# The turns of the parts of five engine programs in a two-layer decoder trunk, laid out anew

**Profiler page.** One profiled execution on the slowest core, in us unless ns is written; L12 is line 12 of the kernel. 1 busy time (PEld: TensorE's weight loads), 2 busy tenths in 40 slices (PEclk: granted clock), 3 DMA queues, 4 the chain that ended last, 5 costly groups with the idle time before them and its releaser, 6 DMA issues.

```text
span 1905.7 us, 33330 instructions; the slowest of 8 cores (1887.8 to 1905.7 us)
## 1 busy us (share of the span) xinstructions
PE 1788.1 (94%) x10037; PEld 823.4 (43%) x10037; DVE 1370.0 (72%) x2059; ACT 1156.2 (61%) x1812; POOL 202.4 (11%) x428
## 2 busy tenths in 40 slices
PE   5787899998999999999899999999999999999999
PEld 2333444444434444444443444444444434443444
DVE  6798678997888664877687866477848765774552
ACT  4688567767767554664758756456547655774330
POOL 1232112221001210101100111101100000000000
PEclk9899999999999999999899999999999999999999
DMA  9999889998627867554477899947642533342445
GB/s 204 196 213 214 206 216 227 216 243 200 159 92 145 144 115 197 177 196 165 93 196 190 187 217 226 246 161 207 198 149 101 166 105 122 136 152 94 134 159 166
DMA packets 97741, 330.25 MB, mean 173 GB/s; under 512 B 11616, under 2 KB 14688, under 8 KB 97568
## 3 DMA queue, kind: packets, MB, share of 16 engines
q1 hardware_dynamic: 75680, 248.76, 41.2%
q0 software_dynamic: 21888, 79.37, 26.2%
HBM read 341.32 MB, written 66.13 MB: 214 GB/s over the span
## 4 chain that ended last, share of the span: by engine, by line
PE 67%; DMA 15%; DVE 6%; ACT 5%; issue 5%; POOL 1%; SPq 0%; DVEq 0%; ACTq 0%; POOLq 0%
PE ps_ps L728 38%; PE ps_ps L938 13%; DMA sb_ring_fw<-w 5%; PE ps_ps L894 5%; DMA w<-sb_ring_fw 5%; PE ps_ps L1067 3%; DMA sb_ring_mw<-w 2%; DMA w<-sb_ring_mw 2%; PE ps_ps L1042 1%; DVE sb_maccw L1596 1%; PE ps_ps L850 1%; PE ps_ps L1024 1%; PE ps_ps L723 1%; PE ps_ps L1045 1%; PE ps_ps L1028 1%
## 5 line engine op out<-in xcount | busy, mean ns | idle before, releaser
L728 PE MATMUL ps_ps<-sb_hF,sb_ring_fw 128*128 128x512 bf16 x2464 | 554.4, 379 | 8.2 <-DMA sb_ring_fw<-w 3.6
L728 PE MATMUL ps_ps<-sb_hM,sb_ring_mw 128*128 128x512 bf16 x1536 | 362.4, 384 | 19.4 <-DVE sb_faccw L1596 9.6
L728 PEld LDWEIGHTS ps_ps<-sb_hF,sb_ring_fw 128*128 128x128 bf16 x2464 | 235.7, 98 | 295.0 <-issue 24.3
L938 PE MATMUL ps_ps<-sb_ring_fw,sb_uF 128*128 128x512 bf16 x1408 | 319.1, 380 | 6.8 <-DMA sb_ring_fw<-w 6.8
L1715 DVE SCALAR_TENSOR_TENSOR sb_faccw<-ps_ps,sb_cst,sb_faccw 128x512 f32<-128x512 f32 x352 | 259.3, 748 | 91.4 <-ACT sb_faccw L1333 75.1
L1596 DVE SCALAR_TENSOR_TENSOR sb_maccw<-ps_ps,sb_cst,sb_maccw 128x512 f32<-128x512 f32 x336 | 247.7, 747 | 33.5 <-ACT sb_maccw L1166 19.1
L728 PEld LDWEIGHTS ps_ps<-sb_hM,sb_ring_mw 128*128 128x128 bf16 x1536 | 144.7, 99 | 198.9 <-issue 49.5
L1333 ACT ACTIVATE sb_faccw<-ps_ps,sb_cst 128x512 f32<-128x512 f32 x176 | 134.9, 773 | 135.2 <-PE ps_ps L728 132.2
L938 PEld LDWEIGHTS ps_ps<-sb_ring_fw,sb_uF 128*128 128x128 bf16 x1408 | 134.2, 98 | 172.3 <-issue 21.7
L1729 DVE TENSOR_TENSOR sb_uF<-sb_uF,ps_ps 128x512 bf16<-128x512 bf16 x176 | 117.3, 681 | 38.9 <-PE ps_ps L728 36.4
L1346 ACT ACTIVATE sb_uF<-sb_faccw 128x512 bf16<-128x512 f32 x176 | 99.7, 620 | 40.6 <-DVE sb_faccw L1715 40.2
(11 more groups left out here) (266 smaller groups left out, 2450.7 us busy)
## 6 DMA issues: line engine op xcount, KB each, us to landing
sb_ring_fw<-w SPq DMA_DIRECT2D x165, 512.0 KB, 4.3
sb_ring_fw<-w POOLq DMA_DIRECT2D x119, 512.0 KB, 10.3
sb_ring_mw<-w SPq DMA_DIRECT2D x116, 512.0 KB, 6.9
w<-sb_ring_fw SPq DMA_DIRECT2D x76, 512.0 KB, 10.9
sb_ring_mw<-w POOLq DMA_DIRECT2D x32, 512.0 KB, 12.2
w<-sb_ring_mw SPq DMA_DIRECT2D x32, 512.0 KB, 10.5
sb_Er<-er_scr SPq DMA_DIRECT2D x28, 512.0 KB, 8.9
sb_xR<-x SPq DMA_DIRECT2D x16, 512.0 KB, 7.5
```

Source lines behind the costliest of these rows:

```text
L728: last = e.matmul(ps[:, bk, :], w[:, kc, :], src[:, kc, :], start=(kc == 0), stop=(kc == 7))
L938: mm = e.matmul(ps[:, bk, :], uF[:, k, t * 128:(t + 1) * 128], w[:, m % 4, :], start=(k == 0), stop=(k == NFC - 1))
```

**Timings so far.**

| | before |
|---|---|
| time, median of 3 runs | 1906.41 us (1904.96 to 1906.56) |
| profiled execution, span of the slowest core | 1905.7 us |
| TensorE busy | 1788.1 us (94%) |
| VectorE busy | 1370.0 us (72%) |
| ScalarE busy | 1156.2 us (61%) |
| GpSimd busy | 202.4 us (11%) |
| HBM read, written | 341.32 MB, 66.13 MB |

**Computes.**

```python
# layer 1: Mamba-2 mixer (8 groups, 4 heads each, chunked scan), then ConvFFN
x = x + mamba2_mixer(rms_norm(x, a_norm), ...)   # in-proj -> causal conv -> SiLU -> scan -> gated group norm -> out-proj
x = x + conv_ffn(x, ...)                         # (silu(causal conv(h @ w_gate)) * (h @ w_val)) @ w_down, 2816 wide
# shared K/V, layer 2: sliding-window (128) grouped attention with sinks, then ConvFFN
k, v = split(rms_norm(x, kv_norm) @ w_kv + b_kv); k = rotary(rms_norm(k, k_norm))
q = rotary(rms_norm(rms_norm(x, b_norm) @ w_q + b_q, q_norm))
x = x + attention(q, k, v, sinks) @ w_o + b_o
x = x + conv_ffn(x, ...)
```

**Patch.** The five strings are replaced by other arrangements of the same letters; each letter stands as often as before, and each part's own steps keep their order. Nothing else differs. The beginning of each string, the removed lines ahead of the added ones:

```diff
@@ -198,61 +198,61 @@
 ORDER = {
     "PE": """
-iiiiiiiiiisiiiiiisssiiiisisssiissssssissssssisisssiiisissiisssissiiisssssisissiiiissssssiiissiiissssssiissiiissssssossoo
-sosooooiooiiooioooifofiffisfffsiifffffiiisisffsisffsiffsififsfsisisfsifsfsisffffiisfsisffsisffsiisffsiffsiisisfsfsfisisf
-fsifffsisisisfsffisisfsiffsiisisffsisfsfsisfffffisisisisffsffsiisfsffisisfsfsffnssfnssnnaaaaaaasaaaaaiaasioaoaaaaaoaaaao
...
+iiiiiiiiiiiiisisisissiiissisiisssssisssissisisissssiisissisississiiissssssiisisiiisssssiisissiiisssssiisissiissssssssoos
+oosooooioioiooiooiofofififsfffisfffififisiisffsisffsfifisfiffssisifsisfsfsisffffiisfsisfisfsfisisfsffiffsiisifsfsisfsisf
+fsffiisfsisfsisfisfisfsfifsisisisfsfffsifsisfifsfisfisisfsfffsisisfffisisfsfsfsfsnfsnsnnaaaaaaasaaaaiaaasioaoaaaaaoaaaao
...
     "ACT": """
-hhhhhhhhhhhhhhhcchhhchhhzczzzzzcccczzzzzczsccssscssbbbbsssgsgscgbzbzbzzzzgssscsggscbbbgcbzzzzzzcgcssgssgcsggcbbzbzzbzzzc
-ssgssgscccbbgzzbbzzzczsssscggbcgscgzzbzbbzzzcsssgsgcgsgcbbgczbbzzzzzsssggssgbbbbhhggggghhhhhhhhhhhhfffffffhfhffffffhhhhh
...
+hhhhhhhhhhhhhhhcchhhchhhzczzzczczcczszzzszczcssscsbcbbsbsgsgssbgzbbzczzzzggcbcssssgsgbgcbzbzbzzzcgszcssgcssbcgbgzzzbzczs
+zssgsgscgbcczzbbbzzzczsssscggbcgscgzbzzbzzbzcbssggssgcsgcgbbczzbzzzgsszssgsbgbbgbhghghhgghhhhhhhhhhffffffhfhffffffhhfhhh
...
     "DVE": """
-ewwhwhwhhhhhchhhccccchhhcccccchhhhhkcchchccccccccccccccsscccccbsbssbbccyyyysssbbscbsbcscyyyysccsscbscbccbccbcygysygcyccc
-cssscccbccbccbgsbsyyyycgsscccbccccccbccbssbggycycysssccycscccbcccbcbsbggycycycyssscscbccbcsccbccbyygyygssgssbbsbbyyyyggg
...
+ewwhhwwhhhhhhhcchccchcchchchcchcchchchckchcccchcccccsccccsscssbcbbcsbyyycysscbcbssbcbyccysyyccccsscbcsbcsbccbgyyyscgcycc
+csccgcbgbcsscccbssbyyccycyssccbcccccbccbssbggycycysssccycsccccbccbcsbbgycycscgyysssscbcccbccccbcbyyyggsgsyssbsbbbyyyyggg
...
     "POOL": """
-hmmmmhmmmmmhhhhmsmmmssssmshhfsssmsssmshhmmsmfsshhmmsssshhmmmmssssmhhmssssshmmssmshmmmllfffllfhhffsfssfsfllhhffflssssshhl
...
+hmmmhmmmhmmmhsmhhmsssmmssshhssfmmmssshmfsmhmssmmhsshssshhsmmmmshsshslmsmshssmmhssmsmmmlffflfhlfhfsfsssllfhhsfflfsfslsshh
...
     "SP": """
-xvvvvvdddevdvdvveeedvvvvddxvvedvvevvdvevevvdvvxvxxvvvmvvccmvvmmdecdmmdcdmcmmmemcdcccdcmcemdcmccccemmcccmecdmmmaccecddmmc
...
+xvvdvvvdeddvvdevvdvevdvvevvvedvdxevvvdveevvvdxvxvvvxvmvvvvmcmmmdeccdmmddcmmcmedcmccdccemcmcmcddcecmcmcmmcecccammcecdmcmm
...
```

More of the change, by code:

```diff
@@ L200 @@
     "PE": """
-iiiiiiiiiisiiiiiisssiiiisisssiissssssissssssisisssiiisissiisssissiiisssssisissiiiissssssiiissiiissssssiissiiissssssossoo
-sosooooiooiiooioooifofiffisfffsiifffffiiisisffsisffsiffsififsfsisisfsifsfsisffffiisfsisffsisffsiisffsiffsiisisfsfsfisisf
-fsifffsisisisfsffisisfsiffsiisisffsisfsfsisfffffisisisisffsffsiisfsffisisfsfsffnssfnssnnaaaaaaasaaaaaiaasioaoaaaaaoaaaao
-aaaiaaiaoaaaoaoaoaaiiaaiaiaaaxaiaaaiaxsiaaaixaiaaaxaiiaaaxaxxaassxiisxxxiissxsisffffiffffsfffsfffffsfsffffsfffffffffffsf
@@ L205 @@
[L205 to L209, removed]
@@ L210 @@
-fffaaaffffffaffafffafffafaaafaffaaafffafaaafxxfafffaafaaffaaafafffaaafffffaafaafafaaxfxxfffffffnxnxxnnaaaafaffaafaafffff
-aaffaffffaaaaaaffffaaaffaaaffaaafaaaffffafafaffaffffaffafaaafafaaafffafaaafxxfafaaaffaafaafxxfaffaaafafaaafafffaaffffxxx
-ffxxxfxffxffffffffffffffffffffffffffffffffffffffffffffffffffffffffffffffffffffff""",
-    "ACT": """
-hhhhhhhhhhhhhhhcchhhchhhzczzzzzcccczzzzzczsccssscssbbbbsssgsgscgbzbzbzzzzgssscsggscbbbgcbzzzzzzcgcssgssgcsggcbbzbzzbzzzc
-ssgssgscccbbgzzbbzzzczsssscggbcgscgzzbzbbzzzcsssgsgcgsgcbbgczbbzzzzzsssggssgbbbbhhggggghhhhhhhhhhhhfffffffhfhffffffhhhhh
@@ L216 @@
[L216 to L225, removed]
-    "DVE": """
@@ L227 @@
-ewwhwhwhhhhhchhhccccchhhcccccchhhhhkcchchccccccccccccccsscccccbsbssbbccyyyysssbbscbsbcscyyyysccsscbscbccbccbcygysygcyccc
-cssscccbccbccbgsbsyyyycgsscccbccccccbccbssbggycycysssccycscccbcccbcbsbggycycycyssscscbccbcsccbccbyygyygssgssbbsbbyyyyggg
-ggwoooohhhwhooofjhohhhhfhjfhhfcchchcffkhccfhfhhhhfcfffcccccfufccccufffccccussscfsfufcccbbbusbyyyyffuuccccfcfssccfffssbfu
-cccbbcscubuyyyfffsggccufuffccccyfsssccfccsbcuubcbbgyffgyyyccfusfsccccffffccuccssscbubcbbfyyfffygsuysgcccccucusscccubsbbc
-ctbctuyyytttgsctccctyttctcstsgstttttctbccbtdcbcsbctyddggtyydccttccycttcssssccccbcbbcsbyyyydgssddngidssnsbibnbnbnvvnnnvvg
@@ L232 @@
[L232 to L241, removed]
@@ L242 @@
-xxmmdddjdiaxxinxnnnnvnnffnjvvvfffftffqffffffuuqqqqqqfqquufqffffqqqfqqufquqqqqqffuuqqqqqqqffqqffufuffqfuqqqqqfffufqqqquuf
-fffuuffmmffmuumffmaffxxmauuuummxxammmmmddamddmmxxzxxxxxzxdddffdffffffffuffffuuuuufffuufuffffufffffffffuuuuuffffuufffffff
-ffuuuuudddddddd""",
+iiiiiiiiiiiiisisisissiiissisiisssssisssissisisissssiisissisississiiissssssiisisiiisssssiisissiiisssssiisissiissssssssoos
+oosooooioioiooiooiofofififsfffisfffififisiisffsisffsfifisfiffssisifsisfsfsisffffiisfsisfisfsfisisfsffiffsiisifsfsisfsisf
@@ new lines @@
+fsffiisfsisfsisfisfisfsfifsisisisfsfffsifsisfifsfisfisisfsfffsisisfffisisfsfsfsfsnfsnsnnaaaaaaasaaaaiaaasioaoaaaaaoaaaao
+aaaaiaiaoaaaoaoaoaaiiaaiaiaaaxaiaaaiaxsiaaaixaiaaxaaiiaaaxaxsxaasixsixxsxiisxsisffffffifsfsffffsffffffsffsfffffsffffifif
+sfsffififsfffffifffffsisfsfsfsfffsffffffffffsffffffffsfifififsisfsfsfsfsiisfffiffisffsfiisfsfsisffiifsfsifffffsisfsiffsf
+fffsfisffsfsfifffiffiiifsfsfsffsffsffsifisfsffffiffisfsfsffsfsfsfffnnananasaaasaaasaaaaisaooaoaaaaoaaiaaaaaaiaaiaoaaaoao
+aoaiaaaiaiaaaaiaaaiaxaaaiaxsiaaaixaiaaaiaxssiaaaxaxxaaiixxxsxsisxsffsifissfsffifsffsfffiffsfffffsfiffisiffsfffisfsfifffs
@@ new lines @@
+ffsiiffissffisfffififssfsfiffsiffifsifsfsffffffffisiffffisisfffffsififfssffffsffffffffffsiffffifsfffffffsfisffsffsfsfsfs
+fsfiffffifisfsfisfsffsfsfsisfffisisfsffsfsfsffsfsfffsfffsfoooofnfoooonnanaaaffaafafaafaafafaafafaaffaaffaafaaaffaaaffaaa
+ffaffaffaffffffaffaffffafaaaffafaaaffffafaaafxffxffaaffaaffafaaafafaaaffafaaaffffxfafaaxffffxfnxfnxxnnaaaafaffaafaaffafa
+ffafffffaaafaaafafffaaaffaafafaaafaafffaffafffafafffaffaafaafafaaafffafaaafxxfafaaaffaafafxxfaaffaaafafaaaffaffaafxxfxff
+ffxxxxfffxffffffffffffffffffffffffffffffffffffffffffffffffffffffffffffffffffffff""",
+    "ACT": """
@@ new lines @@
+hhhhhhhhhhhhhhhcchhhchhhzczzzczczcczszzzszczcssscsbcbbsbsgsgssbgzbbzczzzzggcbcssssgsgbgcbzbzbzzzcgszcssgcssbcgbgzzzbzczs
+zssgsgscgbcczzbbbzzzczsssscggbcgscgzbzzbzzbzcbssggssgcsgcgbbczzbzzzgsszssgsbgbbgbhghghhgghhhhhhhhhhffffffhfhffffffhhfhhh
+hcffcscffucfzsfcscsfcssfcubbbbfzsgcsfcssbgfsgfccbgbubffzsgcsfscbgsfscgcgubbffbzcsbcgsssgfsfcgcubgbffbzbsscsugcsgcsgbcbbz
+sscsggcbsgscgcbbgbzssgcscsgscgbbcbbttzsgsgsnnsngnnsnnngnnnnnnbbbbgqqqlqhlhqlqhlhhghhglgglqqlhhlqqlhlqhqhqhlqlllqqhqllqll
+qqllppddhchpdcdpcphddphhhchhpddpzpdcdxxpxcxpdbdpcxpcddxpsxxsdxxdxszxxxcsscsbfcfbffubffscffuffgsfsfufsfsgffuzfgfbgbbfbfcu
@@ new lines @@
+ffucsgfsssffgfcsggcffbfbbbfffffffzfcscsgfssgfsfgcgucbbfbfbfbzfsucgfscssfcfscggbgfbufbzsfcfcsfusffscggsfgfbubcfbfzbgcsusc
+ssgcgsgbbcbbtzsbgssgssnnnnnnnnnnnnnntgggqqqblqbllbqqlhhhghgghgqllhqhlqhhlhqllhqqqlqlhllhqhqlqlqllqqllpphphddcpcpddpcpddp
+hhhhcpdhhdpzpddcxpcpxxddpcxsscpddxpxxxbxdxdxzsxxscxssbfcbbfcfsfsusffcsffggubffsfggfzubfbccfbfgscfusbfgfscszfsfcufgcfbfbc
+ubfscszcbsfggfsgcsgbcbcfbfzgsbgffffffffssfsfcffufffsgfcucfgffgbfufcfbbfsfusgfssfbgsgffbuzffcbubsgcssgsgbscgbbcbzsggssssb
+ggbbgbggggnnttnnnnnfnnfffnfnffnnnfffffqffqqllqlqqlfqqllfffllqqufllfqqlqlfqllqqflbqqluflqflqflfluffffupffpdpfdpfupdfdppdd
@@ new lines @@
+fupddpppddppfddfppdtfdfptdfnnfnfndnnnnnnnnnnfffffffqqqlqlqfqlflffuflqlqfqqfllllfufqqllfqqlqlfqllqqllfufqqfllffufpfpfpddp
+fupfddpfpdudpddppppddpddpxpxxxddpxxddxxxxxxxxffffuffffuffffuffffuffffuffu""",
+    "DVE": """
+ewwhhwwhhhhhhhcchccchcchchchcchcchchchckchcccchcccccsccccsscssbcbbcsbyyycysscbcbssbcbyccysyyccccsscbcsbcsbccbgyyyscgcycc
+csccgcbgbcsscccbssbyyccycyssccbcccccbccbssbggycycysssccycsccccbccbcsbbgycycscgyysssscbcccbccccbcbyyyggsgsyssbsbbbyyyyggg
+ggooowhhhowhooofjohfhhhhhfhjhhfchcchfhfkccchfcffffcfchhccuhcfffcccfccuscuscfcscffsucfcbcbuubsbfyyfysycccsffcucsscffffcbu
@@ new lines @@
+cbsccccububyyfyfyffscgcccfcscssufgcufcccsbfcubcbgbfgfyfyyysucccsfccucsffufcfcsbcucbccsbbfyuffsyfygsuccccuycgcccstcsubbsc
+bctcbttytttyytutctcsscgycgctcttstscccbsbctbdbccygttytdtygdssctydccscccscccbstbtbctcbcyytyydsgsgddsindbsnibnbnbnnvvvsnvny
+yqyygqqghwqqhggqqqqqqoqqqqqqooqqqqqqqqwohqqqqqhqqqqoqqqqqqooomamcmcccmhhchhhmcchmcchcmcchhahmhkxhmhaxamhcxccccmcxmchcmch
+cmxxzmccxmxxxssxzcccxcbcsbsffffsfffcfbfbuuyfyfffufufcffsufuffufyyucfcfcfsuffucfufffffcsusfuufffggbubsbffbfcucufscyuyfffu
+fuyucccuygcsdcdcddbcscbjgsddsbfddbyfcjffyscffyccyscffcsffscfsccfubcucffbbccbffuffyyusffycccfcsucfcfcycucsggccffcubfbuffs
@@ new lines @@
+sbbuuffuyycgffyfcufcsgffucfysufuccffsucscffbffcuccubfcfffubsbyucyuguccyyctstcgtttscccstttbtsddctccbdbttcbtsttdyytttgysgt
+stsdsydttdtindnnivtvnnnvnvnbbsbqgbyyygyqhqqqggoqqqqowqqqqqqoqoqhqqqqqqqqwhqqqqqhqoqqqqqqqqqooaoaamhhmchccmccmhhccmamhccm
+chhcchhmkhhmxxmcxccchmccmhhcxchcmccmxcxxmzsmxxxxzxsssscbccfbbfbyfffcfccffucyyfffuucffccfyufsffscusfsufucfffsfgfububbcccc
+ucbffyuffucyffsfygfyufcfcffcucccffususfcfuccffcbsfbcuufbccscbuyuycycucycccdccddsdccsggbsbcbccbccscsyyydsjfdfddjfffffccff
```

(24 more changed lines are left out.)

**Effect.** Slower: a run takes 1.3% more time than it did.

| | before | after |
|---|---|---|
| time, median of 4 runs on the same chip | 1906.49 us (1904.96 to 1910.96) | 1931.54 us (1930.1 to 1933.62) |
| ratio, 95% interval | | 1.0128 (1.0113 to 1.0144) |
| span of the slowest core in the profiled execution | 1905.7 us (core 0) | 1928.3 us (core 5) |
| TensorE busy on that core, 10037 matmuls in both | 1788.1 us | 1798.5 us |
| TensorE idle on that core | 117.6 us | 129.8 us |

What follows compares the result with a forecast made beforehand. The prediction took TensorE to bound the kernel; gains of 4 us (earlier chunk scan), 3 us (60 to 200 us) and 2.5 us (later part) summed to 9.5 us, from 1906.4 to 1897 us, range 1876 to 1914 us.

Steps and rivals of the forecast that it cites:

- TensorE bounds the kernel: Whole span: TensorE is busy 1788.14 us; with no operation, wait or transfer changed, the order can only move about 118 us of gaps.
- The decay product comes after nine instead of eleven in-projections: Block start: the product, at 54.31 us before, fills TensorE's gap at 43 to 48 us; first chunk scan starts about 4 us earlier.
- VectorE's finer alternation: From 60 to 200 us: conv taps and state updates alternate more finely on VectorE, gaining 3 us of its 17.
- The later part: Behind 200 us, TensorE 92 to 99% busy: finer alternation gains 2.5 of the 62 us of gaps.
- GpSimd's edge copy: At 45.16 us: the second group's conv waits 3.57 us for this copy, still behind nine weight loads; the stall stays.
- The strongest way to be slower: Handovers between in-order engines: gaps behind 200 us grow by a fifth, adding 12 us, to 1918 us; chance of slower 0.28.

**Why the prediction was wrong.**

The prediction was 1897 us (1876 to 1914), faster; the kernel took 1931.5 us, against 1906.5 before.

The main cause: with the new turns TensorE stands longer in front of VectorE and ScalarE, and it spends more time at half clock, which slows its matmuls. Averaged over the eight cores, its waits for those two grew from 90.7 to 119.4 us, its waits for transfers fell from 15.6 to 5.7, and all its waits together grew by 18.7 us; its time at half clock (1.2 GHz) grew from 35.5 to 59.9 us, so that the same matmuls took 9.0 us more. The two make 27.7 of the 28.0 us by which the mean span grew. That the layout of the turns does this, stretch by stretch, was shown by splicing old and new: new turns in the first 215 us alone made the kernel 0.76% slower, new turns behind 215 us alone 1.06%, and all of them, on the same chips, 1.67%.

Point by point:

- *TensorE bounds the kernel; no operation changes, so the new order can only move its 118 us of gaps.* The first part held: no other engine became the bound. The second missed a term: the clock changed with the gaps, so that the busy time moved too, on the page's core by 10.4 of 22.6 us. One kind of operation changed as well: ScalarE loads its function tables 118 times instead of 106.
- *The decay product comes after nine instead of eleven in-projections, so that it fills a gap of TensorE, and the first group's chunk scan then starts about 4 us earlier.* This is the step that failed first. The product does come after nine in-projections and 4.65 us earlier (49.66 against 54.31 us), but it waits 2.63 us for VectorE there. And the scan needs the decay rows, which VectorE splits behind it; in VectorE's new turns that work alternates with conv taps, its last part starts at 53.46 instead of 47.68 us, and the first state product starts 2.8 us later, not 4 us earlier. I had followed one engine's turns through a chain that goes through three. This step explains only the start of the early loss: averaged over the cores the first group's state product is 1.7 us late, and those of the fifth group are 10.6 us late.
- *From 60 to 200 us VectorE's finer alternation is worth 3 of its 17 us of idling.* Wrong in sign: VectorE's idle time there rose from 17.0 to 22.7 us. Its waits for ScalarE's evictions grew over the whole kernel, from 75.1 to 100.0 us ahead of the ConvFFN's taps and from 19.1 to 37.1 us ahead of the mixer's. This is the wait that the prediction had wrong: its sum took finer alternation as a gain for VectorE and held no price for VectorE's own waits for ScalarE.
- *The later part gains 2.5 of its 62 us.* Wrong in sign: TensorE's idle time behind 200 us rose from 61.5 to 70.2 us on the page's cores.
- *GpSimd's edge copy still stands behind nine weight loads and holds the second group's conv up.* Right: VectorE waits 6.63 us for it at 44.80 us; before, it waited 3.57 us at 45.16. TensorE's wait behind it is 2.63 us at the decay product, where it was 4.39 us at an in-projection; the late decay rows took that saving back.
- *The strongest way to be slower: in-order engines wait for each other at handovers, each gap behind 200 us grows by a fifth, 1918 us.* This is what the waits show, and the mechanism was named, with a chance of 0.28; its size was too small. Behind 200 us the gaps grew by a seventh (8.7 of 61.5 us), but the first 200 us lost 3.6 us as well, and the clock's 10.4 us was not in the price at all.

Two other readings found no support. Late transfers are not the main cause: TensorE's own waits for them fell, and when the one large stall that came from a transfer through another engine (5.36 us behind a late load of x) was taken out, the ratio was 1.0157 against 1.0167 with the stall. Nor does it help to let TensorE's new turns come later: with 64 of them moved behind the next turns of other parts the kernel was 5.09% slower than before, and work moved ahead waited itself, 4.31 us in one place, for VectorE to free its PSUM bank.

What stays open is which engine's new turns, or which property of them, starts the longer waits. It could not be separated by exchange: the new turns of the three compute engines alone cost 5.05%, those of the two that issue transfers 2.38%, both more than the whole change, so such an exchange measures the mismatch it makes. It shows one thing all the same: TensorE's waits for ScalarE rose to 52.7 us per core with the first exchange and stayed at 38.9 with the second (37.2 before), so that they come with the compute engines' turns. ScalarE also loads its function tables more often, since its parts alternate more finely: 118 loads instead of 106. One takes 1283 ns in every row of the trace. The Trainium skill, page "ScalarE: Activation LUTs", section "What ACT_TABLE_LOAD costs", gives the same 1283 ns for the load itself; the trace agrees. The twelve more are 15.4 us of loads on an engine for which TensorE waits 17.7 us longer, though ScalarE's busy time as a whole grew by only 6.8 us. They may be part of the cause of the later loss, but no run tested them alone; of the early loss they are no large part, as with only the early turns new there were 108 loads and with only the later turns new 116.

**What to carry to other kernels.**

The turns of in-order engines are one schedule: a turn is early or late only against the turns of the engines that feed it and that free its buffers, so follow a moved operation through every engine of its chain to the next product of the bounding engine before giving it a gain. To find out where a new order loses, compare both traces at the same pieces of work rather than at the same times, sum the bounding engine's waits by the engine that released them, and splice old and new at a point in time; a local repair of a visible stall can move part of the wait elsewhere (here a stall of 5.36 us taken out brought some 2.6 us) and prove nothing about the rest. Put the clock into the price of small waits: here 18.7 us of waits came with another 9.0 us of slower matmuls.

**What was not expected of the hardware.**

The clock fell although no wait was long. After the change the longest of TensorE's waits behind the first block's start, on the page's core, was 5.4 us, and all the others in the list were under 3 us, yet the time at half clock rose by 24.4 us per core. On the page's core eight matmuls of the in-projection took 1.89 us just ahead of the wait of 2.63 us at the decay product, and the eight behind it took 2.86 us, as the clock fell to half in their midst. The sum of the idle time in a stretch did not tell what the clock would be: from 130 to 200 us TensorE idled 16.7 us before and 17.5 us after, averaged over the cores, and the mean clock was 0.99 before and 0.92 after. With 64 of TensorE's turns moved later there were 128.2 us at half clock in all. The Trainium skill, page "TensorE: Matmul & The Clock Gate", section "Part 1: The HAM clock gate (the "warmup" mystery)", tells of the same two levels, 1.2 GHz when idle and 2.4 GHz when busy; the traces of the two kernels agree in that the granted clock is either full or half.

The load of x that held up three engines after the change, 14.8 us from issue to landing, was no slow one: the eight such loads on the page's core took 4.0 to 17.0 us before and 4.5 to 17.8 us after. What changed is which of them took long. The four loads of block 2, averaged over the cores, landed after 15.5, 16.4, 7.1 and 7.4 us before and after 4.9, 6.9, 13.3 and 16.1 us with the new turns; with 16 of SyncE's turns put back around them they took 15.2, 16.0, 5.6 and 6.7 us. On the page's cores ScalarE was held up by such a load for 1.7 us in all before and 6.3 us after.
